# Spreading u over the sub-steps by copies instead of by TensorE, with the powers and the readout rearranged

## The chip, the cores and the metric

The program runs on the 8 cores of one Trainium2 chip. No core talks to another: each computes 32 of the 256 tokens of the output, and for that reads all the weights. The metric is the device time of the slowest core in microseconds. The unchanged kernel has a median of 655.18 over three runs (652.74 to 656.36).

## The reference

One decoder layer of width 2048 over 256 tokens, in float32. Cut to what matters:

```
h = rms_norm(x) ; u | q | kc vc ks vs kw vw | gates = h @ w_in
bu = einsum('blgh,gph->blgp', u, bb)            # 64 groups of 16 channels, 64 complex states
x_t = a * x_(t-1) + bu_t                         # diagonal, complex, causal
y = Re(c x) + d u ; y = gelu(y) ; y_ssm = a * sigmoid(b), [a b] = y @ w_glu + b_glu
y_nsa = gated sum of compressed, selected and window attention (16 heads, 4 key groups)
x = x + [y_ssm y_nsa] @ w_out
x = x + (silu(h2 @ w_gate) * (h2 @ w_up)) @ w_down ; out = rms_norm(x)
```

a, f and bb are computed from the parameters (exp, cos, sin). The recurrence is linear, so the kernel may sum the 224 tokens ahead of its own 32 in chunks with powers of a, and scan only its own.

## The kernel before, in words

**Stream.** All big weights are one list of 189 tiles of 1 MB (`STREAM`), loaded in order by SyncE into 19 slots of the ring. A load waits until the tile that held its slot has been used (`TAKES`, `FREED`), mostly by PE, so SyncE follows PE's progress. Small loads stand between them: `load_b(3)` (an input matrix), `c_sb`, `gate_w`, `bt`, and the residual `x1` ahead of tile ("out", 12), which waits for `turn_unit`.

**Two-part products.** The weights of u, cmp, key and v are used in halves: ACT copies a half to a rounded high part (`hi(n)`), DVE subtracts it for the low part (`lo(n)`; numbers 23 and 27 on POOL), and PE multiplies high by both parts of h and low by one (`half`, `quarter`, `v_tile`). Three high buffers rotate, so ACT follows PE, DVE follows ACT, and PE waits for both. `keep(i)` scales a finished u tile into `u_t` on DVE.

**State space part.** POOL computes the coefficients `rows_f` in many small steps; PE spreads them (`factors`), ACT copies them out, POOL multiplies them by b (`input_weights`, four times), ACT writes them as blocks (`weights_block`). POOL then makes the rotations `rot` by doubling. DVE makes the tables `pow_in` and `pow_out` of powers of a in six stages between its low parts (`powers`, called for i = 2 to 6, and once behind). The inputs must stand with the four sub-steps of a chunk in four groups of 32 partitions: PE does it by 16 products with slices of the identity (`turn_inputs`), and ACT and DVE copy two quarters each from PSUM to `up` and then the own tokens. `states(m)`, eight times, multiplies blocks of weights by `up`, two PSUM banks each; `own_inputs`, `own_turned` and `chunk_sum` take them out. PE may write the banks again when the sum two before is done. `old_state` folds the chunks with `pow_out`, DVE scans its own tokens, turns them back into four arrays, and `readout` multiplies each by c: 8 tiles x 4 arrays x 4 groups, 128 products of 32 columns. A product in float32 is two matmul instructions, each with its weight load.

**Order on PE.** It is written out by hand: u tiles with factors between them, cmp 0, `turn_inputs`, cmp 1, q 0 and 1, states 0 and 1, cmp 2, q 2 and 3, states 2 and 3, cmp 3, q 4 to 7, states 4 and 5, key 0, states 6 and 7, key 1, v 0, v 1, key 2, v 2, `readout`, `linear_unit` (8 tiles), key 3, v 3, `gate` (64 products of 12 columns), `compress`, `turn_unit`, and then attention between the `project` tiles, the feed-forward part and the end.

**Lines.** All vector helpers record at one line per engine: L890 is a two-input operation on DVE, L478 on POOL, L625 a copy on ACT, L1211 a product and L1214 a transpose on PE, L390 a load of the stream.

## Time and profile before

| | |
|---|---|
| profiled execution | 661.15 us |
| its span, slowest core (7) | 659.3 us; the eight cores 644.9 to 659.3 |
| median of the timed runs | 655.18 us |
| moved by DMA | 203.05 MB, mean 308 GB/s |
| busy shares of PE, weight loads, DVE, ACT, POOL | 72%, 37%, 26%, 16%, 15% |
| the chain that ended last | DMA 57%, PE 23%, DVE 9%, POOL 4%, issue 3% |

The span is the time from a core's first instruction to its last. The chain that ended last is followed back from the end; "issue" in it is time for which the profile shows no reason. The bracket at the end of a timeline row is the idle time before it and what ended it. The granted clock is a share of TensorE's full 2.4 GHz: 0.50 is its lower level.

### The profile page before, as it was taken

What the parts mean: (1) busy time and instruction counts of PE and PEld (TensorE: products, weight loads), DVE (VectorE), ACT (ScalarE), POOL (GpSimd) and SP (SyncE); (2) the same over time, 40 slices, a digit from 0 to 9 for tenths busy, and PEclk for the clock granted to TensorE, in tenths of its full rate; (3) what the DMA queues carried; (4) which work ended last, traced back from release to release, by engine and by line L of the source; (5) the groups of instructions that cost most, each with busy time, mean ns of one, the idle gap of its engine ahead of it and who ended that gap; (6) DMA issues with size and microseconds to landing.
All of it is one profiled execution on the core that took longest, in us unless ns stands there. A gap on an engine that the chain in (4) does not pass through costs nothing.

```text
span 659.3 us, 9051 instructions; the slowest of 8 cores (644.9 to 659.3 us)
## 1 busy us (share of the span) xinstructions
PE 476.4 (72%) x3990; PEld 246.0 (37%) x3990; DVE 174.7 (26%) x305; ACT 105.9 (16%) x186; POOL 102.1 (15%) x124
## 2 busy tenths in 40 slices
PE   3998989998949969865666666566656556566564
PEld 3897948897826634421121121121211100000000
DVE  4879967689607051100000000000000000000000
ACT  5744223243211332200000000000000000000001
POOL 4979996113000000000000000000000000000000
PEclk9999798887868868776555555555565756555566
DMA  8999736997959999999999999999999999999993
GB/s 255 310 327 331 256 101 192 268 310 230 298 167 319 317 320 345 345 344 344 320 346 343 347 343 334 338 348 342 343 344 328 347 337 354 336 344 338 338 341 124
DMA packets 31759, 203.05 MB, mean 308 GB/s; under 512 B 3665, under 2 KB 6161, under 8 KB 8296
## 3 DMA queue, kind: packets, MB, share of 16 engines
q1 hardware_dynamic: 30968, 201.81, 91.9%
q8 instruction: 31, 0.51, 0.4%
q10 hardware_dynamic: 688, 0.62, 0.3%
q14 instruction: 8, 0.07, 0.1%
q0 software_dynamic: 64, 0.04, 0.0%
HBM read 201.61 MB, written 0.85 MB: 307 GB/s over the span
## 4 chain that ended last, share of the span: by engine, by line
DMA 57%; PE 23%; DVE 9%; POOL 4%; issue 3%; ACT 2%; SPq 1%; ACTq 0%; DVEq 0%; POOLq 0%
DMA ring<-stream 56%; PE ps L1211 22%; DVE part L890 3%; DVE low L890 2%; POOL ang L478 1%; DMA dts<-dt 1%; POOL rows_f L478 1%; DVE pow_in L890 1%; SPq L390 1%; PE ps L1214 1%; ACT w_blk L625 1%; DVE pow_out L890 1%; ACT w_hi L625 1%; POOL sc L481 1%; POOL red L478 1%
## 5 line engine op out<-in xcount | busy, mean ns | idle before, releaser
L1211 PE MATMUL ps<-ring,h_t 128*32 128x256 f32 x1408 | 154.6, 590 | 88.9 <-DMA ring<-stream 88.2
L1211 PEld LDWEIGHTS ps<-ring,h_t 128*32 128x32 f32 x1408 | 51.5, 151 | 185.8 <-DMA ring<-stream 126.5
L1211 PE MATMUL ps<-ring,ff_t 128*32 128x512 f32 (+1 forms) x360 | 81.2, 997 | 52.7 <-DMA ring<-stream 52.7
L1211 PE MATMUL ps<-h_parts,w_hi 128*128 128x256 f32 x512 | 74.7, 302 | 2.0 <-ACT w_hi L625 1.8
L1211 PEld LDWEIGHTS ps<-h_parts,w_hi 128*128 128x128 f32 x512 | 69.6, 208 | 8.3 <-ACT w_hi L625 3.6
L890 DVE TENSOR_TENSOR ff<-ps,sg 128x128 f32<-128x128 f32 x11 | 3.2, 291 | 245.4 <-ACT sg L879 245.4
L1211 PEld LDWEIGHTS ps<-ring,ff_t 128*32 128x32 f32 x360 | 9.3, 137 | 124.5 <-DMA ring<-stream 90.3
L890 DVE TENSOR_TENSOR low<-ring,w_hi 128x1024 fp32r<-128x1024 f32 x38 | 50.1, 1322 | 16.4 <-ACT w_hi L625 16.0
L625 ACT ACTIVATE w_hi<-ring 128x1024 fp32r<-128x1024 f32 x40 | 41.5, 1054 | 58.0 <-PE ps L1211 56.4
L1211 PE MATMUL ps<-h_parts,low 128*128 128x256 f32 x256 | 39.3, 300 | 4.7 <-DVE low L890 4.5
L879 ACT ACTIVATE sg<-ps 128x128 f32<-128x128 f32 x11 | 3.1, 278 | 241.1 <-PE ps L1211 241.1
L1211 PEld LDWEIGHTS ps<-h_parts,low 128*128 128x128 f32 x256 | 35.8, 210 | 5.8 <-DVE low L890 5.4
L1186 DVE RECIPROCAL stat<-stat 128x1 f32<-128x1 f32 x2 | 0.3, 164 | 140.2 <-ACT stat L863 140.2
L478 POOL TENSOR_TENSOR tmp<-f_sb,b_sb 128x512 f32<-128x512 f32 x16 | 26.0, 1647 | 3.5 <-ACT f_sb L625 2.4
L860 ACT ACTIVATE junk<-ps 128x512 f32<-128x512 f32 x1 | 0.6, 598 | 130.3 <-PE ps L1211 130.3
L1211 PE MATMUL ps<-w_hi,h_parts 128*128 128x512 f32 x64 | 19.4, 455 | 1.6 <-DVE agg L1017 1.6
L1211 PE MATMUL ps<-ring,mix_t 128*32 128x512 f32 x128 | 18.7, 720 | 0.0
L1211 PE MATMUL ps<-up,w_blk 128*128 128x88 f32 x128 | 17.6, 305 | 0.0
L1211 PEld LDWEIGHTS ps<-up,w_blk 128*128 128x128 f32 x128 | 17.1, 219 | 1.4 <-issue 1.4
L1211 PEld LDWEIGHTS ps<-w_hi,h_parts 128*128 128x128 f32 x64 | 14.3, 228 | 4.7 <-DVE agg L1017 1.9
L890 DVE TENSOR_TENSOR part<-pow_in 128x32 f32<-128x32 f32 (+1 forms) x16 | 13.2, 865 | 0.2
L478 POOL TENSOR_TENSOR tmp<-rot 128x32 f32<-128x32 f32 (+4 forms) x20 | 12.7, 657 | 0.8
(215 smaller groups left out, 395.3 us busy)
## 6 DMA issues: line engine op xcount, KB each, us to landing
ring<-stream SPq DMA_DIRECT2D x183, 1024.0 KB, 32.7
ring<-stream SPq DMA_DIRECT2D x6, 512.0 KB, 12.6
xt<-xt SPq DMA_DIRECT2D x4, 512.0 KB, 9.2
b_sb<-b SPq DMA_DIRECT2D x4, 512.0 KB, 18.7
bias_copies<-bias_sb ACTq DMA_DIRECT2D x1, 576.0 KB, 18.0
c_sb<-c SPq DMA_DIRECT2D x1, 512.0 KB, 12.1
bt<-bias_copies SPq DMA_DIRECT2D x4, 128.0 KB, 8.4
gate_w<-gatew SPq DMA_DIRECT2D x1, 384.0 KB, 8.6
```

The lines of the kernel that those rows point to most:

```text
L390: sp.dma_start(ring[b][:], stream[i]).then_inc(slot_in[b], 16)
L478: return nc.gpsimd.tensor_tensor(o, a, b, op)
L481: return nc.gpsimd.tensor_scalar(o, a, s, s2, op, op2) if op2 else nc.gpsimd.tensor_scalar(o, a, s, None, op)
L625: return nc.scalar.activation(o, a, ACT.Copy, **kw)
L860: nc.scalar.activation(junk[:], x1[:] if n == 0 else ps[:, 7, :], ACT.Square, accum_out=stat[:, 0:1]).then_inc(square_done, 1)
L879: nc.scalar.activation(sg[:, r % 2], ps[:, r % 2, 0:P], ACT.Silu).then_inc(silu_done, 1)
L890: return nc.vector.tensor_tensor(o, a, b, op)
L1186: nc.vector.reciprocal(stat[:, 3:4], stat[:, 2:3]).then_inc(inv2_done, 1)
L1211: return nc.tensor.matmul(o, a, b, start=start, stop=stop)
L1214: return nc.tensor.transpose(o, a, ident)
```

## The change

Inputs: `turn_inputs` and its copies out of PSUM are gone. `spread(q, s)` copies 32 partitions of `u_t` with every fourth token directly to a group of 32 partitions of `up`: ten such copies and all four of the own tokens on ACT, six on DVE, with low and high parts between them. Powers: DVE makes the three inner stages in one block behind `keep(1)`, POOL the outer ones behind its fourth `input_weights`. Low part 23 goes to DVE. Sums: the sum of squares is added up on DVE and reduced by one product. States: the bank pairs are swapped, the v tiles wait for seven chunk sums, `own_turned` of 2 and 3 moves behind the fourth sum. Readout: DVE subtracts and adds the turned states, so that two arrays are read instead of four. Two small loads stand at other places of SyncE's list. The diff, cut to its core:

```diff
-LO_ON_POOL = (23, *POOL_LOWS)
+LO_ON_POOL = POOL_LOWS
...
-                if i == place("cmp", 2):
+                if i == place("q", 2):
 
                     sp.wait_ge(wt_done, 1)
                     load_b(3)
...
-                if i == place("v", 2):
+                if i == place("glu", 0):
 
                     sp.wait_ge(rot_done, 1)
                     sp.wait_ge(wt_done, 4)
...
+            def power(table, to, of, by):
+
+                w = to.stop - to.start
+                t1, t2 = (turned2[:, 4 * i:4 * i + w, :].rearrange("p t r -> p r t") for i in range(2))
+                product(table[:, 1, :, to], table[:, 0, :, to], table[:, 1, :, of], table[:, 0, :, of],
+                        table[:, 1, :, by:by + 1].broadcast_to([P, PAIRS, w]),
+                        table[:, 0, :, by:by + 1].broadcast_to([P, PAIRS, w]), t1, t2)
+
+            def outer_powers():
+
+                pool.wait_ge(pow_in_done, 1)
+                t1, t2 = (turned2[:, 4 * i:4 * i + 1, :].rearrange("p o r -> p r o") for i in range(2))
+                step(nc.gpsimd.memset(pow_out[:, 1, :, OUT - 1:], 1.0))
+                step(nc.gpsimd.memset(pow_out[:, 0, :, OUT - 1:], 0.0))
+                product(pow_out[:, 1, :, 6:7], pow_out[:, 0, :, 6:7], pow_in[:, 1, :, 3:4], pow_in[:, 0, :, 3:4],
+                        pow_in[:, 1, :, 2:3], pow_in[:, 0, :, 2:3], t1, t2)
+                power(pow_out, slice(5, 6), slice(6, 7), 6)
+                power(pow_out, slice(3, 5), slice(5, 7), 5)
+                power(pow_out, slice(0, 3), slice(4, 7), 3)
+                step.then(ts(pow_out[:, 2], pow_out[:, 0], -1.0, ALU.mult))
+                nc.gpsimd.sem_inc(pow_done, 1)
+
             def input_weights(n):
 
                 pool.wait_ge(f_done, n + 1)
@@ -604,8 +627,8 @@
             nc.gpsimd.sem_inc(rot_done, 1)
 
             input_weights(3)
-
-            lo(23)
+            outer_powers()
+
             pool.wait_ge(s_ps, 8)
             nc.gpsimd.memset(c_blk[:], 0.0).then_inc(c_zero, 1)
...
-            def spread(q):
-
-                copy(up[:, q::4, 0:NCH], ps[:, 4 + q, 0:UT * NCH].rearrange("p (t c) -> p t c", c=NCH))
+            def spread(q, s):
+
+                copy(up[32 * s:32 * s + 32, q::4, 0:NCH], u_t[32 * q:32 * q + 32, :, s:OLD:STEP])
 
             def own_inputs(m):
                 b = block_of(m)
                 act.wait_ge(s_ps, m + 1)
...
             factors(3)
             hi(18)
 
-            act.wait_ge(turned_ps, 1)
+            act.wait_ge(proj_done, UT)
             act.wait_ge(zero_done, 1)
-            spread(2)
-            spread(3)
+            for q in range(4):
+                spread(q, 3)
+            hi(19)
+            for q in range(4):
+                spread(q, 2)
+            hi(20)
             for q in (2, 3):
+                spread(q, 1)
+            for q in range(4):
                 last = copy(up[96:128, q::4, NCH:], u_t[32 * q:32 * q + 32, :, OLD:])
             last.then_inc(upa_done, 1)
-            hi(19)
-            hi(20)
             own_inputs(0)
             own_inputs(1)
             weights_block(1)
...
+                if n > 0:
+                    dve.wait_ge(sqs_done, n + 1)
+                    step.wait()
+                    step(tt(sq_sum[:, 0, :], sq_sum[:, 0, :], sq_sum[:, n, :], ALU.add))
+                if n == 3:
+                    step.wait()
+                    dve.sem_inc(square_sum_done, 1)
 
             def lo(n):
...
-            def powers(stage):
-
-                if stage == 0:
-                    dve.wait_ge(cols_done, 1)
-                    for table, w in ((pow_in, IN), (pow_out, OUT)):
-                        step(nc.vector.memset(table[:, 1, :, w - 1:w], 1.0))
-                        step(nc.vector.memset(table[:, 0, :, w - 1:w], 0.0))
-                    step(nc.vector.tensor_copy(pow_in[:, 1, :, 5], cols[:, 3]))
-                    step.then(nc.vector.tensor_copy(pow_in[:, 0, :, 5], cols[:, 4]))
-                    power(pow_in, slice(4, 5), slice(5, 6), 5)
-                if stage == 1:
-                    power(pow_in, slice(2, 4), slice(4, 6), 4)
-                if stage == 2:
-                    power(pow_in, slice(0, 2), slice(4, 6), 2)
-                if stage == 3:
-                    product(tuple(pow_out[:, n, :, 6:7] for n in (1, 0)), tuple(pow_in[:, n, :, 3:4] for n in (1, 0)),
-                            tuple(pow_in[:, n, :, 2:3] for n in (1, 0)), 1)
-                    step(ts(pow_in[:, 2], pow_in[:, 0], -1.0, ALU.mult))
-                    step.wait()
-                if stage == 4:
-                    power(pow_out, slice(5, 6), slice(6, 7), 6)
-                    power(pow_out, slice(3, 5), slice(5, 7), 5)
-                if stage == 5:
-                    power(pow_out, slice(0, 3), slice(4, 7), 3)
-                    step(ts(pow_out[:, 2], pow_out[:, 0], -1.0, ALU.mult))
-                    step.wait()
+            def powers():
+
+                dve.wait_ge(cols_done, 1)
+                step(nc.vector.memset(pow_in[:, 1, :, IN - 1:], 1.0))
+                step(nc.vector.memset(pow_in[:, 0, :, IN - 1:], 0.0))
+                step(nc.vector.tensor_copy(pow_in[:, 1, :, 5], cols[:, 3]))
+                step.then(nc.vector.tensor_copy(pow_in[:, 0, :, 5], cols[:, 4]))
+                power(pow_in, slice(4, 5), slice(5, 6), 5)
+                power(pow_in, slice(2, 4), slice(4, 6), 4)
+                lo(8)
+                power(pow_in, slice(0, 2), slice(4, 6), 2)
+                step(ts(pow_in[:, 2], pow_in[:, 0], -1.0, ALU.mult))
+                step.wait()
+                dve.sem_inc(pow_in_done, 1)
 
             def carried(src, table, to, r, o, j):
 
...
                     dve.wait_ge(bu_done, m + 1)
-                bank = 4 + 2 * (m % 2)
+                bank = 6 - 2 * (m % 2)
...
-                    step(tt(t, rot[:, n, g, :].unsqueeze(1).broadcast_to([P, 2, 4, OWN]), src, ALU.mult))
+                    last = tt(t, rot[:, n, g, :].unsqueeze(1).broadcast_to([P, 2, 4, OWN]), src, ALU.mult)
+                    if n == 0 or m < 2:
+                        step(last)
                 step.wait()
+                if m >= 2:
+                    last.then_inc(turned_done, 1)
+                    dve.wait_ge(turned_done, m - 1)
                 step(tt(bu[:, 0, g, :], ta[:, 0], tb[:, 1], ALU.add))
                 step.then(tt(bu[:, 1, g, :], ta[:, 1], tb[:, 0], ALU.subtract))
 
             def old_state():
 
+                dve.wait_ge(pow_done, 1)
                 step.then(carried([agg[:, n].unsqueeze(2) for n in range(2)], pow_out, [st[:, n] for n in range(2)],
                                   PAIRS, 1, OUT))
 
...
             inverse_roots()
             keep(0)
             keep(1)
-            for i in range(2, UT):
+            lo(7)
+            powers()
+            keep(2)
+            for i in range(3, UT):
                 lo(2 * i + 3)
                 keep(i)
                 if i < UT - 1:
                     lo(2 * i + 4)
-                if i <= 6:
-                    powers(i - 2)
             lo(18)
-            dve.wait_ge(turned_ps, 1)
+            dve.wait_ge(proj_done, UT)
             dve.wait_ge(zero_done, 1)
+            for q in range(4):
+                nc.vector.tensor_copy(up[0:32, q::4, 0:NCH], u_t[32 * q:32 * q + 32, :, 0:OLD:STEP])
+            lo(19)
             for q in (0, 1):
-                nc.vector.tensor_copy(up[:, q::4, 0:NCH], ps[:, 4 + q, 0:UT * NCH].rearrange("p (t c) -> p t c", c=NCH))
-            for q in (0, 1):
-                last = nc.vector.tensor_copy(up[96:128, q::4, NCH:], u_t[32 * q:32 * q + 32, :, OLD:])
+                last = nc.vector.tensor_copy(up[32:64, q::4, 0:NCH], u_t[32 * q:32 * q + 32, :, 1:OLD:STEP])
             last.then_inc(upd_done, 1)
             tt(du[:], u_t[:, :, OLD:], d_col.unsqueeze(2).broadcast_to([P, UT, OWN]), ALU.mult).then_inc(du_done, 1)
-            lo(19)
-            powers(5)
             for m in range(8):
                 lo(20 + m)
-                if m == 2:
-                    dve.wait_ge(rot_done, 1)
-                if m >= 2:
+                if m >= 4:
                     own_turned(m)
                 chunk_sum(m)
                 if m == 3:
+                    dve.wait_ge(rot_done, 1)
+                    own_turned(2)
+                    own_turned(3)
                     own_turned(0)
...
-            step(stt(own2, rot[:, 1], -1.0, bu[:, 1], ALU.mult, ALU.mult))
+            step(tt(own2, rot[:, 1], bu[:, 1], ALU.mult))
             step.then(tt(turned2[:], rot[:, 1], bu[:, 0], ALU.mult))
             lo(32)
             step(tt(bu[:, 0], rot[:, 0], bu[:, 0], ALU.mult))
-            tt(bu[:, 1], rot[:, 0], bu[:, 1], ALU.mult).then_inc(states_done, 1)
-
-            for n in range(33, 36):
-                lo(n)
+            step.then(tt(bu[:, 1], rot[:, 0], bu[:, 1], ALU.mult))
+            lo(33)
+            step(tt(bu[:, 0], bu[:, 0], own2, ALU.subtract))
+            tt(bu[:, 1], bu[:, 1], turned2[:], ALU.add).then_inc(states_done, 1)
+
+            lo(34)
+            lo(35)
             dve.wait_ge(y_ps, 1)
             tt(du[:], du[:], ps[:, 5, 0:UT * OWN].rearrange("p (t c) -> p t c", t=UT), ALU.add).then_inc(ysum_done, 1)
...
-                for n in range(4):
-                    pe.wait_ge(sqs_done, n + 1)
-                    last = mm(ps[:, 6, 0:SEQ], ones[:], sq_sum[:, n, :], start=(n == 0), stop=(n == 3))
-                last.then_inc(sum_ps, 1)
+                pe.wait_ge(square_sum_done, 1)
+                mm(ps[:, 6, 0:SEQ], ones[:], sq_sum[:, 0, :]).then_inc(sum_ps, 1)
 
             def half(n):
...
-                    pe.wait_ge(sum_done, 8)
+                    pe.wait_ge(sum_done, 7)
                 for hf in range(2):
...
-            def turn_inputs():
-
-                pe.wait_ge(f_done, 4)
-                pe.wait_ge(proj_done, UT)
-                for q in range(4):
-                    for s in range(STEP):
-                        last = mm(ps[32 * s:32 * s + 32, 4 + q, 0:UT * NCH].rearrange("p (t c) -> p t c", c=NCH),
-                                  ident[:, 32 * q:32 * q + 32], u_t[:, :, s:OLD:STEP])
-                last.then_inc(turned_ps, 1)
-
             def states(m):
 
                 b = block_of(m)
                 if m == 0:
+                    pe.wait_ge(f_done, 4)
                     pe.wait_ge(upd_done, 1)
                     pe.wait_ge(upa_done, 1)
...
+                if m >= 4:
+                    pe.wait_ge(turned_done, m - 3)
                 for r in range(4):
                     for n in range(2):
                         at_ = COLS // 2 * (r % 2) + n * (NCH + OWN)
-                        last = mm(ps[:, 4 + 2 * (m % 2) + r // 2, at_:at_ + NCH + OWN],
+                        last = mm(ps[:, 6 - 2 * (m % 2) + r // 2, at_:at_ + NCH + OWN],
                                   w_blk[:, 4 * (m % 2) + r, n].rearrange("p g s -> p (g s)"), up[:, 4 * b + r, :])
                 last.then_inc(s_ps, 1)
...
-                    for n, x in enumerate((bu[:, 0], own2, bu[:, 1], turned2)):
+                    for n in range(2):
                         for q in range(4):
-                            last = mm(ps[32 * q:32 * q + 32, 5, OWN * t:OWN * (t + 1)], c_blk[:, 4 * t + q, n // 2, :],
-                                      x[:, 4 * t + q, :], start=(n == 0), stop=(n == 3))
+                            last = mm(ps[32 * q:32 * q + 32, 5, OWN * t:OWN * (t + 1)], c_blk[:, 4 * t + q, n, :],
+                                      bu[:, n, 4 * t + q, :], start=(n == 0), stop=(n == 1))
                 last.then_inc(y_ps, 1)
 
             def compress():
...
-            turn_inputs()
```

## Rows read from the trace of the kernel before

**Rows 1.** The page: busy time by engine, GB/s in 40 slices, the instruction queue.

```profile
PE 476.4 (72%) x3990; PEld 246.0 (37%) x3990; DVE 174.7 (26%) x305; ACT 105.9 (16%) x186; POOL 102.1 (15%) x124
...
GB/s 255 310 327 331 256 101 192 268 310 230 298 167 319 317 320 345 345 344 344 320 346 343 347 343 334 338 348 342 343 344 328 347 337 354 336 344 338 338 341 124
...
q8 instruction: 31, 0.51, 0.4%
```

**Rows 2.** Windows: busy us and count per engine, PEclk, DMA share, GB/s.

```profile
70.00:80.00 10.00, 9.90 (x69) 9.61 (x68) 9.70 (x16) 3.04 (x3) 9.13 (x16) 0.84 0.62 205
80.00:90.00 10.00, 9.70 (x63) 4.63 (x62) 4.33 (x7) 0.00 (x0) 9.21 (x16) 1.00 0.55 188
90.00:100.00 10.00, 8.27 (x76) 6.70 (x76) 9.14 (x9) 3.82 (x6) 9.42 (x8) 1.00 0.29 90
190.00:200.00 10.00, 7.36 (x69) 2.17 (x72) 1.83 (x3) 3.26 (x4) 0.00 (x0) 0.62 0.33 115
```

**Rows 3.** Timeline of PE, 65 to 105: start, us, what, count, idle before.

```profile
65.92 1.73 PE L1211 MATMUL ps<-h_parts,low 128*128 128x256 f32 x8 [2.49 <-DVE low L890]
...
84.18 6.53 PE L1211 MATMUL ps<-u_t,cst 128*32 128x448 f32 x32
90.64 2.18 PE L1211 MATMUL ps<-h_parts,w_hi 128*128 128x256 f32 x16
...
93.74 2.17 PE L1211 MATMUL ps<-h_parts,w_hi 128*128 128x256 f32 x16
97.64 1.22 PE L1211 MATMUL ps<-h_parts,low 128*128 128x256 f32 x8 [1.73 <-DVE low L890]
...
100.66 4.22 PE L1211 MATMUL ps<-up,w_blk 128*128 128x88 f32 x32
```

**Rows 4.** Everything on tile up: ns min/median/max, first and last start.

```profile
L1116 DVE COPY up<-ps x2: 615/620/625, 90.8 to 91.3; 128x448 f32<-128x448 f32 x2
L625 ACT ACTIVATE up<-u_t x2: 414/415/416, 91.8 to 92.2; 32x256 f32<-32x256 f32 x2
L1118 DVE COPY up<-u_t x2: 904/1133/1362, 91.9 to 92.9; 32x256 f32<-32x256 f32 x2
L595 POOL MEMSET up<- x1: 1048/1048/1048, 74.8 to 74.8; 128x1024 f32 x1
```

**Rows 5.** Timeline of DVE, 46 to 80.

```profile
46.44 1.48 DVE L890 TENSOR_TENSOR low<-ring,w_hi 128x1024 fp32r<-128x1024 f32 x1 [3.55 <-ACT w_hi L625]
...
50.57 2.57 DVE L890 TENSOR_TENSOR part<-pow_in 128x64 f32<-128x64 f32 x2
...
79.37 0.60 DVE L890 TENSOR_TENSOR part<-pow_out 128x64 f32<-128x64 f32 x2
```

**Rows 6.** Timeline of PE at the first v tile.

```profile
154.58 3.47 PE L1211 MATMUL ps<-w_hi,h_parts 128*128 128x512 f32 x8 [1.64 <-DVE agg L1017]
```

**Rows 7.** Timeline of DVE behind the states.

```profile
172.76 3.49 DVE L890 TENSOR_TENSOR low<-ring,w_hi 128x1024 fp32r<-128x1024 f32 x3
```

**Rows 8.** Timeline of PE from the readout to the turned unit.

```profile
181.62 0.28 PE L1211 MATMUL ps<-bu,c_blk 128*32 128x32 f32 x8
...
191.66 0.21 PE L1211 MATMUL ps<-bu,c_blk 128*32 128x32 f32 x1 [7.76 <-issue]
191.66 0.34 PE L1211 MATMUL ps<-part,c_blk 128*32 128x32 f32 x8
...
193.20 8.64 PE L1211 MATMUL ps<-ring,y_t 128*32 128x512 f32 x56 [0.99 <-ACT y_t L818]
...
217.16 1.33 PE L1211 MATMUL ps<-gate_w,xg_own 128*32 128x12 f32 x128
...
223.75 0.43 PE L1214 MATMUL ps<-cst,ys 128*128 128x128 f32 x2
```

**Rows 9.** Timeline of SyncE: loads issued from 190 on.

```profile
195.20 16.08 SPq L390 DMA_DIRECT2D ring<-stream  x9
224.27 0.33 SPq L454 DMA_DIRECT2D x<-x_own  x1
```

7 lines of the change are left out of this document (4 added, 3 removed).

## The prediction

> **What bounds the kernel now.** I read the windows first, then the timelines of PE, DVE and SyncE at each place where the DMA share falls, then the timeline of tile up. The 196 MB of the weight stream come through one queue in order; from about 200 us on its engines never rest (about 345 GB/s in [rows 1]), and the end is where the last tile lands. So the reader is to look for the time before 200 us in which the DMA engines are idle, because only that can be won: 3.8 us in 70 to 80, 4.5 in 80 to 90, 7.1 in 90 to 100 and 6.7 in 190 to 200 [rows 2] (one minus the share, times ten). In the other tens from 100 to 190 some twelve more are spread out. SyncE can't load because PE has not given a slot back, so what counts is when PE gets to a point of its program, though it is far from being the longest engine of the second half. PE's own front path is: projections of u, the turn of the inputs, then states, queries and keys, readout, gated unit, and so on.
>
> **The change part by part.** Everything is set against the profiled execution, 661.15 us with a span of 659.3 (1.85 around it). It lies 6.0 above the median of the timed runs, 655.18; I take the difference over and subtract the gain from the median.
>
> *Inputs spread by copies.* PE loses the stretch that turns the inputs, 84.18 to 90.64, which is 6.46 us [rows 3]. Behind it stand two halves of the second cmp tile. The first takes 3.10 (90.64 to 93.74); the second has an idle of 1.73 on a low part that DVE writes late [rows 3], late because ACT and DVE first wait for PE's turn. In the new order the copies need u_t and the zeroed tail alone. The tail is there at 75.8 [rows 4], and u_t by about 83 us, just before PE reaches 84.18 [rows 3]. So PE would go 84.18, two halves 6.3, two queries 1.9 (98.8 to 100.66), and be at its first state product at 92.4 instead of 100.66: 8.2 us = 6.46 + 1.73. Condition: the copies are ready by 92.4. ACT does ten of 32x448 and four of 32x256. A copy of 32x256 takes 0.415 there [rows 4]; at the same time per column 448 take at most 0.73, so 7.3 + 1.7, and two high parts of about 1.0 between them: 11.0 from 80 to 81, so 91 to 92. That fits by a hair at the upper bound, and by 2 us if a fixed part of the 0.415 is not repeated. DVE does six of 32x448. Its row for 128x448 out of PSUM is 0.62, its row for 32x256 out of SBUF 0.90 to 1.36 while POOL turns its rotations [rows 4]. Bounds for one copy 0.6 and 2.4 (1.36 x 448 / 256), so 3.6 to 14 us for six. I take 1.1, nearest to the second row less what its wait for POOL holds: 6.6 us, plus two low parts and the skip product, done at about 91. Cover gone: each microsecond beyond 92.4 costs one, up to 8 at the upper bound.
>
> The Trainium skill has a rule that speaks against these copies: in "GPSIMD Engine Reference", on specifications, GpSimd shares its SBUF interfaces with VectorE, and contends with VectorE instructions that have two SBUF inputs or run in a two-port mode. "VectorE: DVE Perf Modes", in Mode 2x_2P, lets an fp32 copy from SBUF use both ports and never one from PSUM. By that rule the new copies lock against POOL and the old ones did not; the trace agrees in sign, 0.62 from PSUM against 1.13 in the median for fewer columns from SBUF [rows 4].
>
> *Powers.* DVE does 6-instruction complex products. Without POOL a pair of 128x64 takes 0.60, against POOL's input weights 2.57 [rows 5]. Before, they were strewn over the u tiles in six stages, and the last low part of the sixth tile came late: PE idle 2.49 at 65.92 and a granted clock of 0.84 in the window from 70, which was back at 1.00 in 80 to 90 [rows 2, 3]. After, the three inner stages stand in one block in front of the third kept tile, the first two and half of the third ahead of POOL's input weights, in the 3.55 that DVE idles before 46.44 [rows 5]. Block: 2.1 + 2.3 + low part 1.3 + about 4.8 (three operations at 0.3, three at 1.28 under POOL) from 38.9 gives 49.7 with a minus sign; kept tile and low part of the ninth half 2.0, so 51.9. PE wants that low part at 49.7 (factors to 44.5, one half 3.1, the high products of the next 2.1). It idles 2.2 there instead of 2.49 at 65.92, with the same loss of clock; what follows has 1.2 of low part per 3.1 of PE and no powers. The value I take is 0. Bounds: if the block is through early, the idle and half speed go, -2.5 and about -3.4 (the 3.78 for a stretch that takes 2.1 otherwise, and its neighbours), -5.9; if all twelve 64-wide operations pay 1.28, the low part comes 6 later: +6. The outer powers go to POOL behind its fourth input weights, 27 small operations, 10 to 20 us, from about 110; they are wanted by the old state behind the eighth chunk sum, about 147 on the new time line, and POOL has nothing else till then. DVE gets one low part from POOL (1.2) where it waits for ACT. Both at 0.
>
> *One sum of squares.* DVE gets three additions of 128x256, about 0.42 each, in a stretch where it is never idle, so 1.26 on the reciprocal root. PE drops three products but waits: it arrives at the factors at 43.4 instead of 43.2. +0.2.
>
> *Banks swapped, v tiles wait for seven sums.* PE's idle of 1.64 at 154.58 goes [rows 6]. What is late next is DVE: its low parts for the next v halves stand behind the old state and the scans in a row without a gap, so PE meets them within 2 us. I take -0.5 (bounds 0 and -2.8, that is the idle and the 1.2 that the first stretch lost in clock).
>
> *States in place.* DVE gets a subtraction and an addition of 128x1024, 1.2 each, ahead of the last two low parts, which so end at 178.7 instead of 176.25 [rows 7]. PE takes them some 4.3 and 1.1 before the readout's 181.62 [rows 8], so the first may be 0.4 late: +0.3. The states, before ready at 172.76 [rows 7], are ready 3.6 later and still 5 before the readout.
>
> *Two products in the readout.* Here the plain cost is small and the trace shows something else: PE goes through most of the 256 matmuls in 2 us from 181.62, then stands 7.76 us with nothing to wait for, and 25 matmuls follow [rows 8]. The instruction queue moves 31 packets in 0.51 MB, 16 KB each, and PE has 7980 matmuls and weight loads: a packet holds 257 of them [rows 1]. The readout has 512, so PE eats nearly two packets in 2 us, and the one it stands for, ordered when it began the last, comes through engines full of weights. PE begins that last packet 257 instructions before the stop, at 206 of the 512, about 0.9 us after 181.62, and goes on at 191.66: 9.1 us from order to use. In the changed kernel 64 instructions of the turn and 12 of the sums are gone before it. Packet ends fall at 206 + 76 - 257 = 25 in the readout, which now has 256, and then 26 into the gated unit. From the first to the second PE needs the rest of the readout 1.0, the sum and gelu 1.3, two unit steps 2.1: 4.4, against the 9.1 of the order (I allow 6 to 9, as the depth of weights before it varies). So it stands 2 to 5 us there, not 7.76. The next end is 283 behind the readout plus 257 = 540 - 256. Unit, key tile and v tile hold 276, so it begins 7 into the gate, whose 128 matmuls in 1.33 us [rows 8] are 256 instructions: the gate swallows a whole packet as the readout did, and PE stands 5 to 8 us at the compression. Sum from the readout's start: unit begins at +2.4, ends at +15 with the stop (before +22.6), gate +28, stop 6.5, compression 5.2, half clock about 2, turned unit at +43; before 223.75 - 181.62 = 42.1 [rows 8]. SyncE waits for just this before its load at 224.27 and had queued nine tiles from 195.20 on [rows 9]. Those nine need 29.5 us at 320 GB/s [rows 1]. Before, they ran dry 46.5 after the readout's start, because the hole of 6.7 [rows 2] lay before them; after, they follow at once on the two in flight and are dry at +41. PE's +43 then sets it, some 44 with the load's way: gain 2.5, I take 2. Bounds: +1.5 lost, if both stops cost 9; 7 gained, if neither costs.
>
> The Trainium skill's page "Runtime: NRT & Kernel Launch", in Instruction fetch mechanics, calls the crossing of a 16 KiB block of 256 instructions mostly hidden. By that rule the second stop would not be; this trace contradicts it at the readout with 7.76 us [rows 8], and agrees on the size of a block with 257 [rows 1].
>
> Sum: -8.2 + 0 + 0.2 - 0.5 + 0.3 - 2.0 = -10.2, and -0.8 for PE's later work done at the higher clock, an estimate. 655.2 - 11 = **644.2 us**.
>
> **The rivals.** *A, the stops vanish.* PE never waits for instructions behind the change, or the power block is through early: then 5 of readout or 5.9 of powers come on top, 638. For: four of six power operations fall where DVE idles 3.55 [rows 5]. Against: the gate is as dense as the readout. This is what the Trainium skill's rule on instruction fetch, named above, would bring. *B, copies late.* DVE's six copies pay 2.4 each and the first states wait 5 us: 649 to 650. For: 1.36 in [rows 4]; against: PE has two halves and two queries as cover. *C, the stream sets the end anyway.* If the engines' idle before 100 us is only shifted behind it, because PE then outruns its weights, the time is 655. Against: the loads of 100 to 190 lie 15 us and more ahead of use. *D, slower: the power block before the third kept tile.* Place: low part of the ninth half. If POOL's operations start before the block's second third, each of some 15 remaining operations waits 1.28, 19 us in all, the low part comes at 64, PE stands 14 and runs at half clock for a while, 19 in all against 5.9 before: -11 + 14 = 658, and more with B. It decides from 11 us of added stand. Against: POOL can't begin before PE's first factors at 43.2.
>
> **How the numbers follow.** Forecast 0.61, A 0.14, B 0.11, C 0.07, D 0.07. The range runs from A to past B, **637 to 653**; it leaves out D, most of C, and the far end of A. Same means within 0.5%, 3.3 us, about what a measurement can tell. Faster: 0.61 + 0.14 + 0.09 of B = 0.84; same: C and 0.02 of B = 0.09; slower 0.07.
>
> **What would show it.** First state product at 92 to 93 in the timeline of PE; DMA shares of 80 to 100 above 0.55; copies on up of 0.5 to 0.7 on ACT and near 1.1 on DVE; an idle of about 2 before a low part near 50 and none at 66; no issue gap inside the readout, one of 2 to 5 in the gated unit and one of 5 to 8 between gate and compression; DMA share in the ten behind the readout above 0.8. I am wrong if PE stands longer than 5 us near 50, if the first state product is past 95, or if the load behind the turned unit is issued less than 6 us earlier than at 224.27.

## The result, and the profile after

The changed kernel takes **649.11 us** in the median of four runs (648.58 to 650.12), against 655.5 for the kernel before beside it (652.74 to 656.36). The ratio is 0.9912, with a 95% interval of 0.9889 to 0.9935. So it is faster by 6.4 us, where 11 were forecast. In some executions the cores of one die run at a lower granted clock and take some per cent longer; they make the high ends of the ranges below (such as 663.55) and are left out of the ratios. The profiled execution of after took 650.12 us with a span of 648.3 on core 5, its slowest.

The page of after first, the same lines as in [rows 1] but for GB/s: busy time of PE, DVE, ACT and POOL with its instructions, then the instruction queue.

```profile
PE 462.9 (71%) x3824; PEld 237.4 (37%) x3824; DVE 157.0 (24%) x286; ACT 116.5 (18%) x196; POOL 109.1 (17%) x150
...
q8 instruction: 30, 0.49, 0.3%
```

That is 166 matmuls and one packet of instructions fewer. Now the windows of after on core 5 (columns as in [rows 2]).

```profile
70.00:80.00 10.00, 10.00 (x84) 9.91 (x83) 3.89 (x3) 3.04 (x3) 9.53 (x7) 1.00 0.88 269
80.00:90.00 10.00, 6.23 (x41) 6.03 (x41) 5.22 (x8) 8.06 (x8) 8.89 (x20) 0.83 0.29 105
90.00:100.00 10.00, 7.05 (x64) 5.95 (x64) 1.83 (x3) 6.24 (x10) 9.45 (x12) 0.84 0.28 101
190.00:200.00 10.00, 10.00 (x139) 8.77 (x141) 7.93 (x9) 3.32 (x5) 0.00 (x0) 1.00 1.01 337
200.00:210.00 10.00, 5.17 (x114) 4.99 (x106) 0.00 (x0) 2.17 (x4) 0.00 (x0) 0.66 1.00 348
```

Two of the four windows of [rows 2] are filled: 70 to 80 from 0.62 to 0.88, and 190 to 200 from 0.33 to 1.01. The window from 80 has got emptier, 0.55 to 0.29, and the one from 90 stands at 0.28, with 0.29 before. The hole in front of the states has moved by a few microseconds and has not shrunk. The timeline of PE on core 5 says where PE stands.

```profile
33.07 0.67 PE L1243 MATMUL ps<-sq_sum,ones 128*128 128x256 f32 x2 [1.76 <-DVEq L943]
...
87.00 3.46 PE L1243 MATMUL ps<-h_parts,w_hi 128*128 128x256 f32 x16 [3.77 <-ACT w_hi L648]
...
96.22 6.63 PE L1243 MATMUL ps<-up,w_blk 128*128 128x88 f32 x32 [2.95 <-ACT up L648]
...
151.17 1.21 PE L1243 MATMUL ps<-low,h_parts 128*128 128x512 f32 x4 [1.73 <-DVE low L917]
...
155.77 1.20 PE L1243 MATMUL ps<-low,h_parts 128*128 128x512 f32 x4 [1.55 <-DVE low L917]
...
176.76 1.30 PE L1243 MATMUL ps<-bu,c_blk 128*32 128x32 f32 x128
179.02 6.49 PE L1243 MATMUL ps<-ring,y_t 128*32 128x512 f32 x56 [0.96 <-ACT y_t L845]
...
199.30 1.26 PE L1243 MATMUL ps<-gate_w,xg_own 128*32 128x12 f32 x128
200.54 0.29 PE L1243 MATMUL ps<-ring,kk 128*60 128x128 f32 x1
205.66 5.51 PE L1243 MATMUL ps<-ring,kk 128*60 128x128 f32 x63 [4.83 <-issue]
...
211.98 0.38 PE L1246 MATMUL ps<-cst,ys 128*128 128x128 f32 x2
```

The reader is to see: a wait of 1.76 for the one sum of squares; an idle of 3.77 on a high part that ACT writes late, inside the second cmp tile; one of 2.95 on ACT's last copy, and then the first states in 6.63 us, where [rows 3] have 4.22; two low parts late behind the first v tiles; no gap in the readout, which is 128 matmuls in 1.30 us; none in the unit; 4.83 of "issue" behind the gate, 129 products after its begin.

Everything on tile up in after (columns as in [rows 4]), then what SyncE waits for between 60 and 110 us (total, times, longest), then two rows of SyncE's timeline.

```profile
L648 ACT ACTIVATE up<-u_t x14: 412/1000/1057, 81.8 to 95.6; 32x448 f32<-32x448 f32 x10, 32x256 f32<-32x256 f32 x4
L1145 DVE COPY up<-u_t x4: 542/555/618, 81.9 to 83.6; 32x448 f32<-32x448 f32 x4
L1148 DVE COPY up<-u_t x2: 644/664/684, 88.2 to 88.9; 32x448 f32<-32x448 f32 x2
L618 POOL MEMSET up<- x1: 954/954/954, 80.8 to 80.8; 128x1024 f32 x1
```

```profile
SPq L391 <- PE ps L1243: 17.1, 4, 6.7
SPq L369 <- ACT up L648: 15.3, 1, 15.3
```

```profile
96.03 1.27 SPq L391 DMA_DIRECT2D ring<-stream  x3
...
212.44 0.33 SPq L455 DMA_DIRECT2D x<-x_own  x1
```

An ACT copy of 32x448 takes 1.00 us in the median, a DVE one 0.555 to 0.664, and POOL's zeroing of the tail starts only at 80.8 and is through at 81.75. The waits have the line that I had not looked at in before: SyncE stands 15.3 us at line 369, the wait of the one load that goes into the memory of u_t. It waits for the copies and for the skip product, and nothing behind it in SyncE's order can be put in till then. In before the same wait was for DVE's skip product:

```profile
SPq L368 <- DVE du L890: 11.0, 1, 11.0
```

The load went at 95.63 on core 7 of before and goes at 96.03 on core 5 of after. That is why the hole is as wide as it was.

For numbers that compare kernels I give means over the eight cores, each core's value read from the records of its own trace. The idle of DMA is one minus the DMA share, times the length of the stretch.

| kernel | first cmp tile | first state product | load into u_t's memory | idle of DMA, 60 to 100 | same, 175 to 260 | readout | turned unit |
|---|---|---|---|---|---|---|---|
| before | 78.0 | 101.3 | 96.3 | 16.0 | 7.1 | 178.1 | 216.6 |
| after | 74.1 | 96.3 | 96.1 | 15.8 | 2.8 | 174.8 | 209.9 |

PE is 3 to 7 us earlier at each of these points, and of the gain in idle transfer time 4.3 us come from the place behind the readout and 0.2 from the front. In this execution of before, cores 6 and 7 ran at a granted clock of 0.665 and 0.674, and the other six at 0.702 to 0.710. Over cores 0 to 5 alone the readout of before stands at 176.9 and the turned unit at 214.5, against 175.5 and 210.2 in after, so behind the readout the table shows PE's gain too large by some 2 us; the columns of the front and of the idle time change by less than 0.6.

### The profile page after: what moved, and what is told of

Its sections match the earlier page's. It is cut to its first block, busy times and chain, and to the rows that moved or that the text cites. A ratio compares the mean times of both kernels' runs of the same rounds, so it can differ in the third digit from the quotient of the medians.

```text
span 648.3 us, 8744 instructions; the slowest of 8 cores (638.5 to 648.3 us)
## 1 busy us (share of the span) xinstructions
PE 462.9 (71%) x3824; PEld 237.4 (37%) x3824; DVE 157.0 (24%) x286; ACT 116.5 (18%) x196; POOL 109.1 (17%) x150
## 4 chain that ended last, share of the span: by engine, by line
DMA 59%; PE 20%; DVE 8%; POOL 5%; ACT 4%; issue 3%; SPq 1%; DVEq 0%; ACTq 0%; POOLq 0%
DMA ring<-stream 59%; PE ps L1243 19%; POOL tmp L479 3%; DVE low L917 2%; POOL w_t L479 2%; ACT up L648 2%; DVE part L917 1%; DVE bu L917 1%; PE ps L1246 1%; DVE bu L1174 1%; DVE agg L1039 1%; ACT w_hi L648 0%; DVE sq_sum L917 0%; ACT L890 0%; DVE sq L917 0%
## 5 line engine op out<-in xcount | busy, mean ns | idle before, releaser
L1243 PE MATMUL ps<-ring,h_t 128*32 128x256 f32 x1408 | 159.4, 605 | 89.3 <-DMA ring<-stream 88.4
L1243 PE MATMUL ps<-ring,ff_t 128*32 128x512 f32 (+1 forms) x360 | 83.9, 1029 | 50.0 <-DMA ring<-stream 50.0
L917 DVE TENSOR_TENSOR low<-ring,w_hi 128x1024 fp32r<-128x1024 f32 x39 | 53.9, 1384 | 27.7 <-ACT w_hi L648 27.4
L1243 PEld LDWEIGHTS ps<-ring,ff_t 128*32 128x32 f32 x360 | 9.5, 140 | 124.4 <-DMA ring<-stream 92.3
L1243 PE MATMUL ps<-ring,mix_t 128*32 128x512 f32 x128 | 16.2, 635 | 0.0
L1243 PE MATMUL ps<-w_hi,h_parts 128*128 128x512 f32 x64 | 16.0, 391 | 0.0
L479 POOL TENSOR_TENSOR w_t<-tmp 128x512 f32<-128x512 f32 x8 | 14.9, 1861 | 0.6
L648 ACT ACTIVATE up<-u_t 32x448 f32<-32x448 f32 (+1 forms) x14 | 11.8, 843 | 6.7 <-POOL up L618 6.6
L1243 PEld LDWEIGHTS ps<-w_hi,h_parts 128*128 128x128 f32 x64 | 11.8, 188 | 2.5
## 6 DMA issues: line engine op xcount, KB each, us to landing
bias_copies<-bias_sb ACTq DMA_DIRECT2D x1, 576.0 KB, 16.9
```

What stands on the lines that cost most here:

```text
L479: return nc.gpsimd.tensor_tensor(o, a, b, op)
L648: return nc.scalar.activation(o, a, ACT.Copy, **kw)
L917: return nc.vector.tensor_tensor(o, a, b, op)
L1243: return nc.tensor.matmul(o, a, b, start=start, stop=stop)
```

## Experiments

Every run below was timed in five rounds beside the kernel before, but for the one that reads side by side, of which there is one timed execution. Unless something else is said, an edit is to the changed kernel, and the interval is that of the ratio to before.

### The copies

**The parts ahead of the copies.** ACT's high parts 19 and 20 and DVE's low part 19 go ahead of the copies.

```diff
+            hi(19)
+            hi(20)
             act.wait_ge(proj_done, UT)
...
-            hi(19)
...
-            hi(20)
```

> The changed kernel with high parts 19 and 20 on ScalarE, and low part 19 on VectorE, moved ahead of the copies, into the 5 to 6.5 us in which both wait for POOL's zeroed tail. Theory (TensorE's idle of 2.4 to 3.9 us at the second half of cmp 1 is a high part queued behind four copies of 1.0 us): that idle goes; the copies end two parts of 1.05 earlier, at about 94 instead of 96; TensorE is at 88.2 behind the queries and waits there for the copies, one idle of 5 to 6 in place of 3.8 + 2.9; first state product 2 us earlier; time 647 to 648. Rival (the copies alone set it, the order doesn't matter): first state product within 0.5 us, time 649.

649.9 us (647.15 to 652.22), ratio 0.9928 (0.9906 to 0.9951): no gain. The idle of 3.8 in the second cmp tile is gone and a single one of 6.9 stands ahead of the states, whose first product comes at 95.0. That is 1.3 earlier than in after, between the 2 and the 0.5 of the two expectations. So it is mostly the copies' own time that sets the states, and little of it their order; and what was won there did not reach the end.

**The copies' source side by side.**

```diff
-                copy(up[32 * s:32 * s + 32, q::4, 0:NCH], u_t[32 * q:32 * q + 32, :, s:OLD:STEP])
+                copy(up[32 * s:32 * s + 32, q::4, 0:NCH], u_t[32 * q:32 * q + 32, :, 0:NCH])
```

> The changed kernel in which ScalarE's ten spreading copies read columns 0 to 55 of each tile of u_t, which lie side by side, instead of every fourth column; shape, source tile, target and number of copies stay. What it leaves out: the sub-steps 1 to 3 get wrong values, so the states are not the reference's. Theory 1 (the step of four columns in the source makes ScalarE's copy of 32x448 take 1.0 us): the copies fall to 0.6 to 0.75, as the row of 32x256 scales by its columns, and the first state product comes 2 to 3 us earlier than 96.3. Theory 2 (VectorE's copies and GpSimd on the same memory slow them): they stay at 1.0, since those neighbours are the same. Theory 3 (the target, in stripes of 56 columns 88 x 4 apart, or a cost per column): they stay at 1.0 too.

Tile up in this run, core 5:

```profile
L648 ACT ACTIVATE up<-u_t x14: 412/574/577, 84.0 to 93.3; 32x448 f32<-32x448 f32 x10, 32x256 f32<-32x256 f32 x4
L1145 DVE COPY up<-u_t x4: 543/556/608, 84.0 to 85.8; 32x448 f32<-32x448 f32 x4
L1148 DVE COPY up<-u_t x2: 560/598/635, 88.8 to 89.4; 32x448 f32<-32x448 f32 x2
```

The same shape and target now take ACT 0.574 in place of 1.00; DVE's rows, which still step by four, stay at 0.556. Theory 1 holds: what makes ACT's copy dear is the step in the source. What DVE would take without the step no run tries; with it, DVE is as fast as ACT without. The four own-column copies of 32x256, which never stepped, keep their 0.412. The first state product comes at 92.3 in the mean, the load at 92.2, and DMA stands idle 11.1 us between 60 and 100 instead of 15.8. The one timed run is 644.38, beside 655.2 as the fastest of before.

The Trainium skill has the rule that I missed: "SBUF — State Buffer", in Specifications (TRN2), gives SBUF lines of 16 bytes and asks for two hits a line for full bandwidth. Four fp32 columns are 16 bytes, so each element of the stepped copy starts a new line. The trace agrees for ACT with 1.00 against 0.574; for DVE no run here has the copy both ways.

**The copies dealt by price.** With the parts ahead as above, ACT keeps the four of sub-step 3 and the four of the own columns, and DVE takes twelve.

```diff
-            for q in range(4):
-                spread(q, 2)
...
-                spread(q, 1)
...
+            for s in (1, 2):
+                for q in range(4):
+                    last = nc.vector.tensor_copy(up[32 * s:32 * s + 32, q::4, 0:NCH], u_t[32 * q:32 * q + 32, :, s:OLD:STEP])
```

> The changed kernel with the copies dealt out anew: ScalarE keeps the four of sub-step 3 and the four of the own columns (4.0 + 1.7 us by its 1.0 and 0.41 each), VectorE takes the other twelve (12 x 0.6 = 7.2), and high parts 19 and 20 and low part 19 go ahead of all copies. Theory 1 (the copies are late because ScalarE pays 1.0 for each): both queues are through at 90 to 92 instead of 96, TensorE has no stop of 3.8 in the second cmp tile nor of 3 ahead of the states, and the first state product moves from 96.3 to 91.5 to 93 in the mean over the cores. Rival 2 (the late zeroed tail sets them, and VectorE's copies grow to above 1 us beside GpSimd when there are twelve): first state product at 95 to 97. For the end: if the first 100 us count at all, v tile, readout and last tile come 2 to 4 us earlier and the time is 644 to 647; if what is won there is absorbed, as it was with the parts ahead of the copies, the readout stays within 1 of 175 and the time within 1.5 of the changed kernel's 649.

643.56 us (640.11 to 649.46), ratio 0.9832 (0.9796 to 0.9869). Tile up, PE at the first states, and SyncE, each on core 4:

```profile
L648 ACT ACTIVATE up<-u_t x8: 412/706/1040, 83.5 to 88.9; 32x448 f32<-32x448 f32 x4, 32x256 f32<-32x256 f32 x4
L1145 DVE COPY up<-u_t x8: 574/586/614, 85.9 to 90.1; 32x448 f32<-32x448 f32 x8
L1142 DVE COPY up<-u_t x4: 553/557/619, 83.5 to 85.3; 32x448 f32<-32x448 f32 x4
```

```profile
90.81 5.50 PE L1240 MATMUL ps<-up,w_blk 128*128 128x88 f32 x25 [1.99 <-DVE up L1145]
```

```profile
91.27 1.28 SPq L391 DMA_DIRECT2D ring<-stream  x3
```

DVE's copies keep 0.557 to 0.586 when there are twelve, so rival 2 is out. The first state product comes at 89.8 in the mean (6.5 earlier than after), the load into u_t's memory at 90.3, and the idle of DMA from 60 to 100 falls to 9.9. The time falls by 5.5 more. This one deal gives nearly as much again as the whole change did; the 644 to 647 that I expected were a little high.

### The one sum, and the end of the packet

**The four products back.**

```diff
-                if n > 0:
-                    dve.wait_ge(sqs_done, n + 1)
...
-                pe.wait_ge(square_sum_done, 1)
-                mm(ps[:, 6, 0:SEQ], ones[:], sq_sum[:, 0, :]).then_inc(sum_ps, 1)
+                for n in range(4):
+                    pe.wait_ge(sqs_done, n + 1)
+                    last = mm(ps[:, 6, 0:SEQ], ones[:], sq_sum[:, n, :], start=(n == 0), stop=(n == 3))
+                last.then_inc(sum_ps, 1)
```

> The changed kernel with the four products of the sum of squares back on TensorE and the three additions gone from VectorE. Theory (the additions cost, since VectorE is never idle there and TensorE then waits for the last one): TensorE's idle of 1.8 to 2.8 us ahead of the sum goes, its first factors start near 43.9 on the mean of the cores instead of 46.0, everything behind moves up by 2 us, POOL's input weights with it, and the time falls from about 649 by 1.5 to 2 us, to 647 to 647.5. Rival (the start of the factors is set by POOL's coefficients anyway, and the trace's 2 us are chance): first factors within 0.5 of the changed kernel's, time 649.

645.93 us (645.46 to 646.09), ratio 0.9872 (0.9856 to 0.9887). The sum's product starts at 30.3 instead of 33.5 and the first factors at 43.2 instead of 46.0. But the stop behind the gate is gone as well, and the turned unit comes at 200.3 instead of 209.9. Two things had changed: the wait, and the place of every later instruction in its packet, by 12. The next two runs take them apart.

**Twelve instructions alone.**

```diff
+                for n in range(3):
+                    mm(ps[32 * n:32 * n + 32, 3, 0:16], ones[:, 0:32], ones[:, 0:16])
                 mm(ps[:, 6, 0:SEQ], ones[:], sq_sum[:, 0, :]).then_inc(sum_ps, 1)
```

> The changed kernel with three more products of 32x32 by 16 columns ahead of the one for the sum of squares: 12 instructions of TensorE and under 0.3 us, so the packets of instructions end 12 earlier against the program, as with the four products back, while the sum stays where it is. Their result is not used. Theory 1 (the place of the packet's end in the gate makes the stop behind it): factors stay at 46, the stop of 4.8 us between gate and compression is below 1 us, and the turned unit comes 4 to 7 us earlier than 209.9. Theory 2 (the earlier factors and the load put in earlier made the stop go): the stop stays at 4 to 5 us and the turned unit at 209 to 211. For the time, theory 1 with a stream that had its slots anyway: within 1.5 of 649; if the stop behind the gate is what sets the end: 645 to 647.

647.18 us (646.47 to 648.05), ratio 0.9884 (0.986 to 0.9907). The factors stay late, at 46.7. The stop is gone on all eight cores, which had it with 4.4 to 5.3 us in after; the timeline of PE on core 4 has no idle between the gate and the end of the compression:

```profile
196.72 1.44 PE L1243 MATMUL ps<-gate_w,xg_own 128*32 128x12 f32 x128
198.16 3.71 PE L1243 MATMUL ps<-ring,kk 128*60 128x128 f32 x64
```

Theory 1 holds for the stop. The other runs say the same. The four with after's count of PE's instructions (parts ahead, side by side, copies dealt, powers strewn) keep the stop at the same matmul, the one 129 behind the gate's begin, on all eight cores, with 4.1 to 6.6 us, however early PE gets there. By the medians 1.9 of the 3.2 us that the four products gave are the packet's end, and 1.3 the earlier factors; each ratio is uncertain by some 1.5 us, so the split is not sharp. DMA by queue, in 202 to 204 us of after (core 5) and in 195 to 196 of this run (core 4), with the one packet of instructions in each:

```profile
q8 instruction: 1, 0.02, 4.0%
```

```profile
q8 instruction: 1, 0.02, 9.0%
```

In after the packet is brought 2.7 us or more behind the gate's begin at 199.30, when PE has run through its own; here it comes at least 0.7 ahead of the gate, which begins at 196.72. The packet moved by 3.4 us or more against the gate, and the last twelve instructions before it take PE about 1.5. So the order is not given just when the last packet is begun, as I had it. The gate opens with two waits (lines 1375 and 1377); that PE's sequencer runs ahead of the products and is held there, and orders only behind it, would fit, but no run tries it.

**A hundred and twenty-eight instructions ahead of the states.** Their result is not used.

```diff
+            for n in range(32):
+                mm(ps[32 * (n % 4):32 * (n % 4) + 32, 3, 0:16], ones[:, 0:32], ones[:, 0:16])
```

> The changed kernel with 32 products of 32x16 more on TensorE (128 instructions; nobody reads what they write) where it waits for the copies, ahead of the first state product. Theory (the stand of 4.4 to 5.3 us behind the gate is a wait for a packet of 257 instructions, and depends on where the packets end): the ends move 128 instructions ahead, one lies before the readout, the next in the gated unit's neighbourhood, one in the middle of the gate; the issue gap behind the gate falls below 1 us, another of at most 2 us may come at the turned unit, the turned unit starts 4 to 5 us earlier after the readout (30.5 us instead of 35.1), and the time falls by 2 to 4 us, to 645 to 647. Rival (the stand belongs to the compression's own inputs, its weights or its keys): the gap stays at 4.4 to 5.3 and the time at 649.

647.33 us (644.64 to 654.54), ratio 0.9908 (0.9879 to 0.9938). The stop behind the gate is gone here too, and one of 1.3 to 2.0 stands ahead of the turned unit. This is the same reading for PE: the turned unit comes 29.5 us behind the readout's start instead of 35.1, where 30.5 were expected. The time doesn't confirm the price: by the medians the run is 1.8 us below after, as the one with twelve instructions, but by the ratios only 0.3, and it can't be told from after.

### The parts alone

**The readout of the change in the kernel before.** The edit is the part of the change's diff behind the scans, and the two products in place of four:

```diff
+            step(tt(bu[:, 0], bu[:, 0], own2, ALU.subtract))
+            tt(bu[:, 1], bu[:, 1], turned2[:], ALU.add).then_inc(states_done, 1)
...
+                    for n in range(2):
```

> The kernel before with nothing but the readout changed: two arrays, two more operations of 128x1024 on VectorE. Theory (instruction packets): the ends that lay at 206 and 463 of the readout's 512 instructions now lie at 206 of its 256 and at 207 behind it, then at 464 behind it, which is inside the gate (276 to 532); no stand of 5 to 7.8 us in the readout, the linear unit starts 2.3 to 2.6 us after the readout's start instead of 9 to 11.6; between 207 and 464 TensorE takes about 4 us, the order 5 to 6, so a stand of 1 to 3 us stays in the gate; time down by 3 to 5 us from 655.5, to 651 to 652. Rival (a readout's cost is its matmuls, the stand is something else): the stand stays, and the time is within 1 us of before. Second rival (VectorE's two operations delay the low parts behind): TensorE idles 1 us or more in the tiles ahead of the readout and the time is 654 to 656.

649.51 us (647.7 to 650.92), ratio 0.9926 (0.9909 to 0.9943). No stop in the readout, the unit or the gate, where 1 to 3 us had been expected in the gate. The turned unit comes 27.6 us behind the readout's start, against 38.6 in before. DMA is idle 2.0 between 175 and 200 instead of 6.7, and the front stays as it was.

**Everything but the readout.**

```diff
-                    for n in range(2):
...
+                    for n, x in enumerate((bu[:, 0], own2, bu[:, 1], turned2)):
```

> The changed kernel with the readout of before: four products for a state and the two multiplications without the subtraction and addition. What is left is the spread by copies, the powers and the sum of squares. If the parts add (the whole is worth 6.4 and the readout alone about 5.5), this is within 1.5 of before, 653 to 656, though TensorE's readout starts 3 us earlier; a stop of 6 to 8 us stands inside the readout again, some 38 products from where it was before, since 76 instructions fewer go ahead of it. Rival: the 3 us that the front wins fill the hole of the transfers at 190 to 200 by themselves, and the time is 650 to 652, with the readout's own gain lying on top of the same hole and not adding. Third: the last packet of the readout now begins elsewhere, and the stop is over 9 us or two of them, 656 to 660.

654.52 us (651.38 to 663.55), ratio 0.9995 (0.9976 to 1.0015). No difference. On cores 4 to 7, whose granted clock stayed at 0.69 or more in this profile, the readout begins at 173.2, some 4 us earlier than on cores 0 to 5 of before (176.9). Three stops take it back, seen in PE's timeline on core 5: one in the readout, one in the unit, one behind the gate.

```profile
175.12 0.22 PE L1240 MATMUL ps<-part,c_blk 128*32 128x32 f32 x2 [1.50 <-issue]
...
181.14 7.04 PE L1240 MATMUL ps<-ring,y_t 128*32 128x512 f32 x43 [1.97 <-issue]
...
208.01 6.00 PE L1240 MATMUL ps<-ring,kk 128*60 128x128 f32 x63 [4.92 <-issue]
```

And the hole has only gone on by twenty microseconds (windows of the same core):

```profile
200.00:210.00 10.00, 5.08 (x157) 4.36 (x157) 1.31 (x3) 2.77 (x4) 0.00 (x0) 0.80 0.94 310
210.00:220.00 10.00, 9.16 (x98) 6.40 (x96) 0.00 (x0) 2.88 (x7) 0.00 (x0) 0.86 0.33 105
```

In the mean over cores 4 to 7 DMA is idle 2.9 between 175 and 200 and 6.9 between 200 and 260, 9.8 in all against 7.1 in before. So the front of the change by itself brought PE to the readout earlier, and the stream got nothing of it.

**The powers put back between the u tiles.**

```diff
-            lo(7)
-            powers()
-            keep(2)
-            for i in range(3, UT):
+            for i in range(2, UT):
...
+                if i <= 4:
+                    powers(i - 2)
```

> The changed kernel with the three inner stages of powers put back between the u tiles, as before, in place of the block ahead of the third kept tile; the outer powers stay on GpSimd. Theory 1 (the block spares TensorE the late low part near 66 us, its idle of 2.49 and the half clock behind it): an idle of 1 to 3 us in front of a low part between 55 and 68 comes back, cmp tile 0 begins 1 to 5 us later than 74.1 in the mean, and the first state product 0 to 3 later, since the copies wait for GpSimd; time within 1.5 of 649 or up to 651. Rival 2 (the stages without the outer ones are light enough to hide): no idle over 0.7 between 46 and 83, cmp tile 0 at 74, time 648 to 650. For the place of the block itself: if it costs something, low parts 7 and 8 come earlier here and the third tile of u begins earlier by up to 1.

651.42 us (650.44 to 653.0), ratio 0.9917 (0.989 to 0.9945), the ratio of the changed kernel. PE on core 3:

```profile
70.35 2.08 PE L1244 MATMUL ps<-h_parts,low 128*128 128x256 f32 x8 [3.76 <-DVE low L917]
...
97.15 3.12 PE L1244 MATMUL ps<-up,w_blk 128*128 128x88 f32 x15 [1.82 <-ACT up L648]
```

The idle on the late low part is back, 3.76, and the first cmp tile begins at 81.6 instead of 74.1. Yet the first state product comes at 97.5 instead of 96.3. So the block of powers wins 7.5 us for PE at the first cmp tile, and PE gives 6.3 of them back by waiting for the copies. Theory 1 holds, with more idle and a later cmp tile than it said (1 to 3, and 1 to 5).

### The version that beats both

**The copies dealt by price, and the four products back.** The two edits above together.

> The same new deal of the copies, and the four products of the sums of squares are back on TensorE in place of VectorE's three additions. Theory 1 (the three additions cost 2 to 2.8 us on the first factors, and the copies 3 to 4 on the states, and they add): factors at 43.3, first state product at 89 to 91, and with the stop behind the gate gone as in the kernel with the four products alone, 641 to 644 in the end. Rival 2 (the second saving is hidden by the first): first state product at 92 to 94 and a time within 1 of the 645.9 of the four products alone.

639.08 us (637.99 to 648.36), ratio 0.9754 (0.9732 to 0.9776).

> The same kernel that gave 639.1 us, run beside the one with the readout of before, so that the two are compared on one chip. Expected: 637 to 641 and a ratio to before of 0.973 to 0.979; if the first result was the chip's and not the kernel's, 643 or more.

639.92 us (639.55 to 642.63), ratio 0.9794 (0.9774 to 0.9815). That is 14 to 15 us below before by the medians, and 9 to 10 below after. The intervals of the two ratios hardly overlap, while the two medians lie 0.8 apart; I would count on 14. Three windows on core 3, 60 to 100, 175 to 200 and 200 to 260, of before, after and this kernel, show where it comes from (the share of DMA is the last number but one):

```profile
60.00:100.00 40.00, 35.26 (x291) 27.82 (x294) 33.00 (x42) 9.88 (x12) 37.21 (x45) 0.91 0.59 200
175.00:200.00 25.00, 18.86 (x367) 10.44 (x366) 9.14 (x10) 4.23 (x5) 0.00 (x0) 0.86 0.77 273
200.00:260.00 60.00, 50.94 (x497) 29.36 (x499) 20.64 (x57) 21.68 (x60) 0.00 (x0) 0.87 1.00 335
```

```profile
60.00:100.00 40.00, 33.40 (x380) 31.46 (x380) 17.87 (x22) 22.82 (x26) 37.63 (x42) 0.93 0.61 211
175.00:200.00 25.00, 22.01 (x368) 14.46 (x358) 15.89 (x18) 8.74 (x11) 0.00 (x0) 1.00 0.92 292
200.00:260.00 60.00, 47.34 (x416) 25.93 (x419) 13.90 (x49) 17.14 (x53) 0.00 (x0) 0.83 0.99 335
```

```profile
60.00:100.00 40.00, 36.81 (x339) 35.28 (x338) 23.10 (x29) 19.98 (x24) 37.63 (x41) 0.87 0.76 250
175.00:200.00 25.00, 23.89 (x329) 17.54 (x325) 14.26 (x16) 7.57 (x14) 0.00 (x0) 1.00 0.99 321
200.00:260.00 60.00, 46.71 (x391) 21.71 (x383) 14.19 (x50) 15.40 (x48) 0.00 (x0) 0.82 1.00 344
```

From 175 to 200 the share goes 0.77, 0.92, 0.99; in the front 0.59, 0.61, 0.76: the change filled the one, the new deal fills part of the other.

**The same with the readout of before.** The edit of the run above with everything but the readout, on top of the two.

> The kernel with the copies dealt anew and the four products of the sums back (639.1 us), with the readout of before: four products for a state, no subtraction and addition. Theory 1 (the front's gain and the readout's are separate, and the front alone came out at nothing since its copies were too late): about 6 slower than 639, so 643 to 647, and 8 to 12 faster than before. Rival 2 (a long readout with its stops of TensorE eats whatever the front wins, as in the kernel with the front of the change alone): 650 to 655, with a hole of 6 to 8 us in the transfers between 175 and 260 us. Rival 3 (once TensorE is ahead of the stream by 10 us the readout's stops are covered by tiles on their way): within 2 of 639.

643.47 us (641.89 to 647.3), ratio 0.9846 (0.982 to 0.9871), on the same chip as the one before it. Theory 1 holds in the time: with the copies in time and the four products back the front gives 10.8 us by itself, and the readout 3.5 more, less than the 5 it gives on the kernel before. How much of the 10.8 the copies give is not separated, since the four products also move the ends of the packets: the third stop of the run with the front alone is nearly gone (at most 1.1), and stops of 0.9 to 1.8 in the readout and 2.3 to 4.7 in the unit remain.

The front in all these kernels, means over the cores:

| kernel | first cmp tile | first state product | load into u_t's memory | idle of DMA, 60 to 100 | time, us |
|---|---|---|---|---|---|
| powers strewn | 81.6 | 97.5 | 97.3 | 16.9 | 651.4 |
| before | 78.0 | 101.3 | 96.3 | 16.0 | 655.5 |
| after | 74.1 | 96.3 | 96.1 | 15.8 | 649.1 |
| parts ahead | 74.1 | 95.0 | 94.8 | 14.4 | 649.9 |
| four products back | 71.2 | 94.4 | 94.2 | 14.2 | 645.9 |
| source side by side | 74.5 | 92.3 | 92.2 | 11.1 | 644.4 |
| copies dealt | 73.8 | 89.8 | 90.3 | 9.9 | 643.6 |
| copies dealt, four products | 71.5 | 88.2 | 88.6 | 9.7 | 639.9 |
| the same, readout of before | 71.5 | 88.2 | 88.7 | 8.5 | 643.5 |

The load's place and the idle of DMA go together, some 0.9 us of idle for each that the load comes later, though among the last three rows they hardly do, and no run moves the load's wait alone. The first cmp tile and the idle don't: the block of powers makes 7.5 in the one and 1.1 in the other. The times come from several chips: beside them before took 654.3 to 655.5, but 657.3 beside "powers strewn" and "source side by side", and the latter is a single execution.

## Why the forecast came out as it did

Sign and range held (637 to 653), and of the 11 us forecast 6.4 came. Several steps missed, in both directions: the inputs were to give 8.2 and gave 1.2, the readout was to give 2.0 and gave about 5. That the sum came as near as it did is luck to that extent.

**What bounds the kernel.** "SyncE can't load because PE has not given a slot back" was true of the hole at 190, and false of the largest one. From 84 to 96 us SyncE waited for whoever reads u_t last (the wait at line 368 above), and in before too. I read the windows and PE's timeline and not SyncE's waits in that stretch. So I counted the gain at the first state product, where the stream doesn't see it.

**Spread by copies, -8.2.** From the first cmp tile to the first state product before takes 23.3 us and after 22.2, so the step gave 1.2. The term that failed is the copy on ACT: "at the same time per column 448 take at most 0.73" scaled a row that doesn't step to one that does, and ACT paid 1.00. The one on DVE, taken at 1.1, is 0.555 to 0.664, so the bounds were wide and the value was wrong twice, each time on the side that hid the better deal. The second miss is the start: the zeroed tail was put at 75.8 [rows 4], and stands at 81.75, since POOL's three input weights, which go before it, began at 48.26 instead of 45.54 and took 32.3 us instead of 29.0. The condition of 92.4 fell by 3.6, as the last copy ended near 96. With the copies dealt by price, and the tail as late, the same stretch takes 16.0 us, 7.3 less than in before. The mechanism was right, its price was not. The prediction's own line "I am wrong" if "the first state product is past 95" was met, with 96.3.

**Rule on the shared memory ports.** What I feared of DVE's copies beside POOL doesn't appear: 0.555 with POOL busy 8.89 of 10 us in the window from 80, and 0.537 to 0.691 for all 48 over the cores. So the trace does not bear out, for these copies, the rule by which they were to lock against POOL. Rival B had the place right, late copies, and the wrong engine.

**Powers, 0.** The favourable bound was the true one. The block runs from 39.59 to 45.50 on core 5 with pairs of 128x64 at 0.37 to 0.38, all ahead of POOL's first input weight; I had half of its third stage under POOL. Two rows of DVE and one of POOL, core 5:

```profile
44.54 0.38 DVE L917 TENSOR_TENSOR part<-pow_in 128x64 f32<-128x64 f32 x2
...
45.22 0.28 DVE L920 TENSOR_SCALAR pow_in<-pow_in 128x224 f32<-128x224 f32 x1
```

```profile
48.26 3.53 POOL L479 TENSOR_TENSOR tmp<-f_sb,b_sb 128x512 f32<-128x512 f32 x2 [7.00 <-ACT f_sb L648]
```

No idle of PE above 0.7 stands between 46 and 83 us. From the first factors to the first cmp tile after takes 28.1 us and before 34.1, 6.0 less, as the bound of -5.9 said; the run with the powers strewn, whose idle is larger than that of before, prices the block at 7.5. In the time it is worth nothing that can be measured, since the copies and not PE set what follows. So rival A's condition came true and its 5.9 did not.

**Sum of squares, +0.2.** Measured +2.1 at the first factors in the mean (43.9 to 46.0), and 2.8 against the run with the four products. I had added up DVE's three additions, 1.26, and forgotten two things: each stands in front of a low part, so PE gets to the sum later too, and behind the wait of 1.76 the granted clock of core 5 is 0.66 from 34 to 38 us, so that 16 matmuls take 3.34 there instead of 2.19 in the next half tile.

**v tiles, -0.5.** As argued, the idle on the eighth sum is gone and DVE's low parts are late at once: on core 1, 1.79 and 1.02 in before, 1.21 and 1.55 in after. That is nothing, within what was said.

**States in place, +0.3.** From the first v tile to the readout 0.5 longer in the run with the readout alone, 0.8 between the last two versions. Right in size.

**Readout and instructions, -2.0.** Nearly all that the change brought lies here, about 5 of 6.4 us, and I had it at two. Right: no stop in the readout, and one behind the gate in which PE stood 4.4 to 5.3 us (5 to 8 were said), where a packet's end was worked out: the stop falls 129 products behind the gate's begin, 258 instructions, so the packet began 1 into the gate instead of 7. From there to use are 6.4 us, in the 6 to 9 that I allowed. Wrong: the stop of 2 to 5 in the unit never came, so the turned unit is 35.1 behind the readout instead of 43. Wrong too was the base: 42.1 was read on core 7 of before, whose granted clock was 0.62 and 0.81 in the windows from 190 and 200; over all cores it is 38.6, and over cores 0 to 5 37.6. And the cover: I let the nine tiles run dry at 41 and PE come at 43, but DMA idles only 1.1 between 200 and 260, so the stop of 4.8 cost at most about 2 (1.9 by the medians with twelve instructions; 1.8 by the medians and 0.3 by the ratios with 128), and not all of itself. The Trainium skill's sentence on this, in "Runtime: NRT & Kernel Launch", Instruction fetch mechanics, is that the crossing is mostly hidden. The traces agree with "mostly": in after one packet's end of the ten between 100 and 260 us shows, with 4.83.

**What it adds up to.** Up to 600 us the idle of DMA falls by 4.8 us in the mean over the cores (37.5 to 32.7), while the spans fall by 7.8 in the two profiled executions and the timed medians by 6.4. Most of the difference is cores 6 and 7 of before with their lower clock: over cores 0 to 5 the idle falls by 4.4 and the spans by 4.7. The 1.7 between this and the timed 6.4 I can't assign. The -0.8 for a higher clock shows nowhere: the mean granted clock of the timed runs is 0.70 in both kernels. The time of rival C, 655, is what the front gave by itself (654.52), but PE's stops took it and not a want of weights.

The signs named ahead: DMA shares of 80 to 100 above 0.55 (0.29 and 0.28: wrong); first state product at 92 to 93 (96.3: wrong); ACT's copies 0.5 to 0.7 (1.00: wrong) and DVE's near 1.1 (0.555 to 0.664: wrong); none idle at 66 (right); an idle of 2 near 50 (none: wrong); DMA share in the ten behind the readout above 0.8 (0.75 to 0.89 over the cores: on the line); the load behind the turned unit earlier by at least 6 than 224.27 (212.44: met, but by the slow clock of core 7 in before: over cores 0 to 5 it goes from 214.9 to 211.0, only 3.9 earlier); no issue gap in the readout (right), one in the unit (wrong), one of 5 to 8 behind the gate (4.4 to 5.3: right in place).

## What to carry to other kernels

When a stream sets the end, list what its issuing engine waits for in each hole, and price an edit at that wait and not at the busiest engine's next milestone: here the engine of the matmuls came 5 us earlier and the load behind u_t not at all. Price a copy by a row with the same step in its source, and deal copies between engines by the measured price of each. Adding or removing a dozen instructions of PE anywhere moves the end of every later packet of instructions, and can make or remove a stop far away, so a gain or a loss of some 2 us has to be tested with dummy instructions before it is put down to the edit.

## What was not expected of the hardware

- ACT copies 32x448 fp32 in 1.00 us where the source steps by four columns, and in 0.574 where it lies side by side; DVE takes 0.555 with the step.
- Twelve instructions of PE more, 160 us ahead, took away a stop of 4.4 to 5.3 us on all cores, and moved the packet of instructions by 3.4 us or more against the gate.
- With the front of the change, the readout of 256 matmuls has three stops, in it, in the unit and behind the gate (1.50, 1.97 and 4.92 on core 5), and without it one, in the readout (7.12 on core 5; 7.76 in [rows 8]): the sum is about the same, and only the place differs.
